# Moving the dt tile ahead of the first SSD tile in a hybrid SSD and HGRN2 encoder layer

### Which function is being tuned?

```python
proj = h @ w_in
z, xbc, dt_raw, hq, hf, hi, hg, gates = jnp.split(proj, _split_points(IN_WIDTHS), axis=-1)
...
xbc = jax.nn.silu(depthwise_conv_centred(xbc, conv_w, conv_b))   # 5 taps
dt = jax.nn.softplus(dt_raw.reshape(b, L, 2, SSD_HEADS) + dt_bias)
A = -jnp.exp(a_log)
...
acs = jnp.cumsum((dt * A).reshape(b, c, Q, G, Hg), axis=2)
xdt = (x * dt[..., None])
```

### Which lines change?

The dt tile is computed first in the stage, and its reading on VectorE moves into the step `norm2`, together with four memsets. The dt transposes and the rest of softplus come right after the first SSD tile instead of after the first hq tile. Five operations of softplus (`steps_in`) run between the taps of the first SSD tile's convolution. `low_until(n)` writes low halves up to block n - 1.

```diff
@@ plan
+    tile("dt", 0, 1, KT * 2 * HEADS)
+    step("norm2")
     tile("ssd", (0, 0), 1)
-    step("norm2")
-    tile("dt", 0, 1, KT * 2 * HEADS)
+    step("dt_turn")
     tile("ssd", (0, 1), 1)
     step("conv", 0)
     own("hq", 0)
     step("conv", 1)
-    step("dt_turn")
     step("turn_h")
     tile("ssd", (0, 2), 1)
@@ TensorE: the tile that waits for the low parts of the input is now dt
-                        ring_tile(arg, x_hi, x_lo, FULL, m=2 * HEADS)
+                        ring_tile(arg, x_hi, x_lo, FULL, m=2 * HEADS, ready=lambda i: pe.wait_ge(xl_ok, KT + i + 1))
...
-                            ring_tile(arg, x_hi, x_lo, FULL, ready=lambda i: pe.wait_ge(xl_ok, KT + i + 1))
+                            ring_tile(arg, x_hi, x_lo, FULL)
@@ VectorE
+            def steps_in():
+
+                u = USE["dt_turn", 0]
+                dx, e = m["dtw"][0][:, :, :], m["dtw"][1][:, :, :]
+                own.wait()
+                a = aux_in(u)
+                bias = row[:, RDTB:RDTB + 2 * HEADS]
+                own.add(dve.tensor_tensor(dx[:, 0:4], a[:, 0:P].rearrange("p (c h) -> p c h", c=4), bias.unsqueeze(1).broadcast_to([P, 4, 2 * HEADS]), add))
+                dve.tensor_tensor(dx[0:XT, 4], a[0:XT, P:P + 2 * HEADS], bias[0:XT, :], add).then_inc(aux_free[u % 4], 1)
+                own.wait()
+                dve.wait_ge(*aux_read(u))
+                dve.scalar_tensor_tensor(e, dx, -1.0, dx, mul, ALU.max).then_inc(dt_abs, 1)
+                dve.wait_ge(dt_abs, 1)
+                own.add(dve.tensor_scalar(dx, dx, 0.0, None, ALU.max))
@@ ssd_in, between the taps
                     elif i == 2:
                         low_until(ahead + k + 1)
+                    elif i == 0 and k == 1:
+                        steps_in()
+                        low_until(ahead)
                     elif k == 1:
                         low_until(ahead + (q == 3))
@@ norm2
                     dve.wait_ge(const_got, 32)
+                    own.add(dve.memset(m["dtw"][0][:, :, :], 0.0))
+                    own.add(dve.memset(ssd["bt"][:, 3, :], 0.0))
+                    for n in (1, 5):
+                        own.add(dve.memset(ssd["xw"][n][:, :], 0.0))
                     dve.wait_ge(rs_ok, 2)
+                    t, k = TILE["dt", 0], 2 * HEADS
+                    tile_in(t)
+                    dve.tensor_tensor(by_two(m["dtraw"][:, :]), two(slot[t % 2])[0:k], by_two(rs[0:k, :]), mul).then_inc(slot_free[t % 2], 1)
...
-                    ssd_in(0)
@@ dt_turn: the memsets and the five operations above are gone from here
-                        if k in (11, 3):
-                            low_until(nxt + (3 if k == 11 else RING + 1))
+                        if k == 3:
+                            low_until(nxt + RING)
```

More of the change, by code:

```diff
@@ L1825, in _ @@
                             add_square(d)
[L1826 to L1830, removed]
+                    elif kind == "ssd":
                         ssd_in(4 * a[0] + a[1])
@@ L1927, in _ @@
                     dx, e, q1, q2, poly = (v[:, :, :] for v in m["dtw"])
[L1928 to L1941, removed]
                     dve.wait_ge(dt_exp, 2)
```

### What does the profiler show before the change?

How to read it: one execution, slowest core, us unless ns; L and a number is a source line. 1 busy time by engine, 2 the same in 40 slices (tenths; PEclk the granted TensorE clock), 3 DMA queues, 4 the chain that set the end, 5 groups by cost and what they waited for, 6 DMA issues and landing times. The chain is left out here.

```text
span 877.1 us, 15222 instructions; the slowest of 8 cores (871.8 to 877.1 us)
## 1 busy us (share of the span) xinstructions
PE 843.6 (96%) x5981; PEld 790.0 (90%) x5981; DVE 689.7 (79%) x998; ACT 501.3 (57%) x760; POOL 240.7 (27%) x162
## 2 busy tenths in 40 slices
PE   6999999999999999999999998989999999999996
PEld 6899999999999999999798896789999998778764
DVE  5997888887888885468979998577556679999876
ACT  5634444444334343446667768865555568687766
POOL 0472342342333334300000000337766641110000
PEclk9999999999999999999899999999999999999999
DMA  8532442432432414535635345553232226999995
GB/s 225 182 87 46 117 121 65 129 107 68 123 92 74 118 58 132 182 110 144 184 108 157 106 133 157 191 192 96 83 100 86 72 79 207 324 339 320 342 318 181
DMA packets 39239, 130.64 MB, mean 149 GB/s; under 512 B 4224, under 2 KB 6016, under 8 KB 39040
## 3 DMA queue, kind: packets, MB, share of 16 engines
q1 hardware_dynamic: 39024, 129.39, 49.2%
q10 hardware_dynamic: 144, 0.27, 0.1%
HBM read 129.12 MB, written 0.52 MB: 148 GB/s over the span
## 5 line engine op out<-in xcount | busy, mean ns | idle before, releaser
L1054 ACT ACTIVATE whi<-raw 128x1024 fp32r<-128x1024 f32 (+4 forms) x260 | 238.7, 936 | 120.3 <-PE slot L772 70.4
L2079 POOL TENSOR_TENSOR wlo<-raw,whi 128x1024 fp32r<-128x1024 f32 (+3 forms) x80 | 162.6, 2038 | 442.8 <-ACT whi L1054 442.7
L1443 DVE TENSOR_TENSOR wlo<-raw,whi 128x1024 fp32r<-128x1024 f32 (+2 forms) x180 | 197.1, 1126 | 23.3 <-ACT whi L1054 22.4
L678 PE MATMUL slot<-x_ring,whi 128*128 128x266 f32 (+3 forms) x1248 | 167.2, 290 | 4.5 <-DVE g L1733 1.9
L678 PEld LDWEIGHTS slot<-x_ring,whi 128*128 128x128 f32 (+1 forms) x1248 | 158.8, 188 | 7.4 <-issue 5.1
L678 PE MATMUL slot<-x_ring,wlo 128*128 128x266 f32 (+3 forms) x624 | 85.4, 286 | 0.0
L678 PEld LDWEIGHTS slot<-x_ring,wlo 128*128 128x128 f32 (+1 forms) x624 | 80.2, 187 | 0.2
L772 PE MATMUL slot<-x_ring,whi 128*128 128x266 f32 x408 | 77.3, 287 | 1.0 <-DVE u L1538 1.0
L1054 ACT ACTIVATE whi<-s 128x512 fp32r<-128x512 f32 (+1 forms) x51 | 39.4, 773 | 48.2 <-PE slot L678 20.7
L772 PEld LDWEIGHTS slot<-x_ring,whi 128*128 128x128 f32 x408 | 63.7, 188 | 1.1 <-issue 1.1
L772 PE MATMUL slot<-x_ring,wlo 128*128 128x266 f32 x204 | 58.3, 286 | 0.0
(11 more groups left out here) (341 smaller groups left out, 1813.9 us busy)
## 6 DMA issues: line engine op xcount, KB each, us to landing
raw<-w_all SPq DMA_DIRECT2D x195, 512.0 KB, 5.7
raw<-w_core SPq DMA_DIRECT2D x16, 512.0 KB, 4.7
raw<-w_all SPq DMA_DIRECT2D x16, 384.0 KB, 3.8
raw<-w_all SPq DMA_DIRECT2D x16, 320.0 KB, 3.2
row<-rvec SPq DMA_DIRECT2D x1, 2088.0 KB, 11.7
h<-x_in SPq DMA_DIRECT2D x7, 266.0 KB, 10.0
raw<-w_all SPq DMA_DIRECT2D x6, 256.0 KB, 9.9
mat<-cmat SPq DMA_DIRECT2D x1, 576.0 KB, 7.3
```

The lines of the kernel that those rows point to most:

```text
L678: mm = pe.matmul(s[0:m, BANK * bank:BANK * bank + c], w[b % RING][:, m * i:m * (i + 1)], x(i, u, u + c), start=(i == 0 and n == 0), stop=( ...
L1054: ins = act.activation(whi[b % RING][:, c], src, ACT.Copy)
L1443: ins = dve.tensor_tensor(wlo[b % RING][:, v], src[:, 0:v.stop - v.start], whi[b % RING][:, v].bitcast(F32), sub)
L2079: ins = pool.tensor_tensor(wlo[b % RING][:, v], src[:, v.start - c.start:], whi[b % RING][:, v].bitcast(F32), ALU.subtract)
```

### How fast was the old version?

| | |
|---|---|
| time, median of 3 runs | 879.01 us (877.7 to 904.17) |
| profiled execution: its time, its span | 878.91 us, 877.1 us |
| TensorE busy | 843.6 us (96%) |
| VectorE busy | 689.7 us (79%) |
| ScalarE busy | 501.3 us (57%) |
| GpSimd busy | 240.7 us (27%) |

### What did the forecast say?

The prediction took TensorE to set the pace where the change acts, with VectorE waiting. It added 1.5 us of stall and 1.5 us of clock, 3.0 in all, to 878.5, for 881.5 us, range 875 to 887.

### What happened to the run time?

The kernel now needs 0.6% more time.

The changed kernel takes 884.31 us (median of 4 runs, 883.12 to 884.68) beside 879.01 us for the kernel before (median of 3, 877.7 to 879.7): a ratio of 1.006, with a 95% interval of 1.0041 to 1.008. It is slower by about 5 us, which is within 2%. The profiled execution took 883.98 us; its slowest core spans 882.2 us.

What follows compares the result with a forecast made beforehand.

Steps and rivals of the forecast that it cites:

- within 2%: Whole kernel: time within 2% of the kernel before, chance 0.95; slower by over 2% 0.04, faster by over 2% 0.01.
- The wait in the first hq tile: First hq tile: TensorE wants the last block's low half near 408.2, ready near 413.4, a new stall of about 5.2 us.
- VectorE was the later engine there, so most of the stall is absorbed: At the third convolution: VectorE arrives near 421.3 instead of 422.44, so only 1.5 us of the 5.2 us stall is carried.
- the stall: Term of the sum for TensorE's new wait in the first hq tile: 1.5 us carried of about 5.2.
- the old wait for the dt sums: TensorE's 0.94 us wait for the dt sums in the kernel before, forecast to go.
- The clock: The longer stall should bring an earlier clock fall, adding 1.5 us; the old fall, 425 to 430, was read as about 2 us.
- The named way to the other side: Whole kernel: the new stall is absorbed whole and the clock fall after the dt sums goes with their wait, for 875 us.

### Why was the prediction right in its direction and short in its size?

**The cause.** The changed kernel is about 5 us slower because VectorE runs the rest of softplus, 6.60 us in one piece, ahead of the second convolution. The low weights of the first hq tile's last block are written inside that convolution, so TensorE, which needs them, waits 6.89 us once, where it had waited 1.28 us in two places. On core 6 the changed stage became 4.81 us longer: 5.47 us more idle time on TensorE, less 0.66 us of busy time. With the dt transposes and all of softplus moved back behind the second convolution, and the dt tile still first, the kernel took 879.4 us beside 880.4 for the kernel before and 886.2 for the changed one on the same chip (ratio 1.0003, interval 0.9978 to 1.0027).

**The wait in the first hq tile: forecast 5.2 us, measured 6.89.** The place, the engine and the block were right. The rest of softplus was 6.6 us long as forecast. It began 1.5 us late: the opening of softplus took 1.45 us instead of 1.1, and behind it VectorE waited 1.20 us for the high half of the next block, since ScalarE wrote that half only after its two exponentials, the first of which waited for the opening. That indirect wait was missing from the sum. TensorE also reached its need 0.1 us sooner than forecast. In VectorE's timeline nothing overtook the 6.60 us of softplus. The Trainium skill, in "TensorE: Matmul & The Clock Gate", section "Architectural detail: the array is 16× 32×32, not 1× 128×128", calls the queues of VectorE and ScalarE strict first-in, first-out; the trace agrees.

**"VectorE was the later engine there, so most of the stall is absorbed": wrong.** This is the step that failed. The prediction saw VectorE reach the third convolution at 421.3 us, ahead of the 422.44 of the kernel before, and so let only 1.5 us of the 5.2 us stall into the time. VectorE was in fact free at 420.49 us, 421.7 by the kernel before's times, close to the forecast. But the slack of VectorE does not absorb a stall of TensorE, which sets the pace; only idle time of TensorE itself does. VectorE then waited 3.60 us for TensorE, until 424.09 (425.3 by the times of before), because the third ring tile began late and ran in part at half clock. Before the change TensorE was idle for only 1.42 us of 65 on core 6, so there was nearly nothing to swallow a new wait. Its idle time grew by 5.47 us in place of the forecast 1.5. What was recovered was the old wait for the dt sums (0.94 us) and a wait of 0.34 just before it.

**The clock: the moved fall was right, its account was not.** Before, the clock fell after the dt sums and cost 3.4 us by an estimate from the granted clock; after, it falls during the new wait and costs 3.1 us by the same estimate, both on core 6. The prediction read 2 us for the old fall, as it counted only the 5 us up to 430 and the fall went on behind them, and it added 1.5 us for the new one. The two about cancel: TensorE's busy time in the changed stage is 0.66 us shorter than before. Keeping TensorE busy through the wait with 24 unused products held the clock at 1.00 and made the changed kernel 2.1 us faster, 884.1 against 886.2 us. That is about what the new fall costs; it is not to be taken as a part of the 5 us, since the kernel before pays for a fall as well. The granted clock was 0.50 in the wait, 1.2 GHz, and 1.00, 2.4 GHz, once the work ran on, and the 0.58 of before is a mean over a stretch that holds both. The Trainium skill, in "TensorE: Matmul & The Clock Gate", section "What's actually happening", has these two levels, set by how busy the engine has been; the trace agrees.

**The sum and the range.** Forecast +3.0 us on 878.5, for 881.5; measured +5.3 on 879.0, for 884.3, inside the range of 875 to 887. The forecast "within 2%" held. Of the two terms, the stall was 4 us too small (1.5 against 5.47) and the clock 2.2 us too large (1.5 against -0.66), so that the sum came as near as it did is in part luck. The named way to the other side, 875 us with the new stall absorbed whole, asked for idle time on TensorE that was not there.

### What carries over to other kernels?

Where one engine both finishes a side computation and feeds the engine that sets the pace, a move of the side computation has to be priced by what stands behind it in the same queue: here 6.6 us of softplus, done at 410.27 us for products that TensorE began at 429.48, put ahead of a 1.2 us write that was due. Ask first whether the pace-setting engine has idle time near by; with 1.4 us of 65 idle, a new wait goes almost wholly into the time. When such a piece has to come early, cut it at the writes that fall due inside it, and look for the next thing that it holds back: one write moved into the chain took the wait from 6.89 to 0.67 us and laid bare another of 3.16.

### What was not expected of the hardware?

The price of the same fall of the clock differs between cores of one execution: after the same wait of 6.89 us the same 32 products took 5.79 us on core 6 and 4.54 on core 0. The waits alone do not settle whether the clock falls either. With the low half written inside the softplus chain every core had the same waits of 0.7 and 3.2 us in the first hq tile and before the third ring tile, and the clock fell on three cores and stayed at 1.00 on five. With TensorE kept busy through the long wait, the clocks of cores 2 and 6 fell to 0.66 in 430 to 435 us. Core 0 of the changed kernel, run again without the extra products, had 0.77 there, so it is not shown that the extra products only put the fall off.
